# The input norm's squares: summed on TensorE one row at a time instead of in pairs made on VectorE

## The edit

TensorE now sums all eight squared rows by themselves, sixteen products instead of eight, and all before the first index tile. VectorE no longer adds pairs and no longer waits for ScalarE's squares. The first index weight tile is issued by ScalarE's queue right behind the parameters, and no longer by SyncE's queue behind the input. ScalarE executes a one-column Identity into a buffer as soon as the parameters have landed, ahead of its wait for the input.

```diff
@@ -278,7 +278,7 @@
         xg_even = sem("xg_even")
         xg_odd = sem("xg_odd")
         turn_rd = sem("turn_rd")
-        sq_pair = sem("sq_pair")
+        sq_odd = sem("sq_odd")
         sq_rd = sem("sq_rd")
         ssq_mm = sem("ssq_mm")
         first_rstd = sem("first_rstd")
@@ -391,7 +391,7 @@
             for i in range(4):
                 c = slice(i * 2 * NT, (i + 1) * 2 * NT)
                 eng.dma_start(regX[:, c], xT_d[:, c]).then_inc(x_in[i], 16)
-            load_tiles(eng, QI, range(CT))
+            load_tiles(eng, QI, range(1, CT))
             eng.dma_start(steps[:, :], steps_d).then_inc(steps_in, 16)
             eng.dma_start(pages[:, :, :], bass.AP(tensor=pages_d.tensor, offset=0, ap=[[4 * NPG // 2, 2], [0, HD], [1, 4 * NPG // 2]])).then_inc(const_in, 16)
             eng.dma_start(keyoff[:, :], keyoff_d).then_inc(const_in, 16)
@@ -505,7 +505,7 @@
                     gather(kidxT[1][:, b4, j * P:(j + 1) * P], ci_rows, row_i[:, b4, j:j + 1], kidx_in[1])
 
             eng.wait_ge(xg_even, KT // 2)
-            eng.wait_ge(sq_pair, KT // 2)
+            eng.wait_ge(sq_odd, KT // 2)
             index_keys(0, 4)
 
             def rope(t, out, parts=P):
@@ -573,8 +573,10 @@
                 return bank[e % 4]
 
             eng.dma_start(par[:, :], par_d).then_inc(par_in, 16)
+            load_tiles(eng, QI, range(1))
 
             eng.wait_ge(par_in, 16)
+            nc.scalar.activation(root_eps[:, :], par[:, 0:1], ACT.Identity)
             for k in range(0, KT, 2):
                 eng.wait_ge(x_in[k // 2], 16)
                 nc.scalar.activation(xgT[:, k, :], xT[:, k, :], ACT.Identity, scale=par[:, G_PRE_MIX + k:G_PRE_MIX + k + 1]).then_inc(xg_even, 1)
@@ -1023,9 +1025,7 @@
             for k in range(1, KT, 2):
                 eng.wait_ge(x_in[k // 2], 16)
                 vec.tensor_scalar(xgT[:, k, :], xT[:, k, :], par[:, G_PRE_MIX + k:G_PRE_MIX + k + 1], None, ALU.mult).then_inc(xg_odd, 1)
-                link(vec.tensor_tensor(hnT[:, k, :], xT[:, k, :], xT[:, k, :], ALU.mult))
-                eng.wait_ge(sq_even, k // 2 + 1)
-                vec.tensor_tensor(hnT[:, k, :], hnT[:, k, :], hnT[:, k - 1, :], ALU.add).then_inc(sq_pair, 1)
+                vec.tensor_tensor(hnT[:, k, :], xT[:, k, :], xT[:, k, :], ALU.mult).then_inc(sq_odd, 1)
 
             def inverse_rms(norm):
                 roots = roots_before(norm)
@@ -1534,19 +1534,18 @@
 
             eng.wait_ge(averager_rd, 1)
             def squares_in(first, last):
-                for i in range(first, last):
-                    eng.wait_ge(sq_pair, i + 1)
-                    mean_square("in", hnT, 2 * i + 1, first=1)
+                for k in range(first, last):
+                    eng.wait_ge(sq_odd if k % 2 else sq_even, k // 2 + 1)
+                    mean_square("in", hnT, k)
 
             def input_ready(k):
                 eng.wait_ge(xg_odd if k % 2 else xg_even, k // 2 + 1)
 
-            squares_in(0, 2)
+            squares_in(0, KT)
             for m in range(CT):
                 w = weights(QI, m)
                 if m == 0:
                     product(E_QI, 0, lambda k: w[:, k, :], xgT, ready=input_ready)
-                    squares_in(2, 4)
                     product(E_QI + 1, 1, lambda k: w[:, k, :], xgT)
                 else:
                     tile_product(E_QI + 2 * m, w, xgT)
```

## The computation

```python
def _rmsnorm(x, g):
    xf = x.astype(jnp.float32)
    y = xf * lax.rsqrt(jnp.mean(xf * xf, axis=-1, keepdims=True) + EPS)
    return (y * g.astype(jnp.float32)).astype(x.dtype)
...
    hn = _rmsnorm(x, g_pre_mix)
    xl, gate, q, k, v, qi, ki, wi = _split_proj(hn @ w_in)
    q = _rope(q.reshape(B, T, N_HEADS, HEAD_DIM), pos)
    k = _rope(k.reshape(B, T, N_HEADS, HEAD_DIM), pos)
    v = v.reshape(B, T, N_HEADS, HEAD_DIM)
    qi = _rope(qi.reshape(B, T, IDX_HEADS, IDX_DIM), pos)
    ki = _rope(ki[:, :, None, :], pos)[:, :, 0, :]
```

## The kernel as it stood

| what | value |
|---|---|
| time, median of 3 | 813.6 us (813.38, 817.75 and 813.6) |
| span of the profiled execution, first to last instruction | 814.0 us |
| mean granted TensorE clock in it | 0.988 of full speed |
| busy: TensorE, VectorE, ScalarE, GpSimd | 772.5, 513.2, 450.3, 100.9 us |
| share of the chain that ended last: TensorE, VectorE, ScalarE, transfers | 84%, 5%, 4%, 3% |
| first transfer of the input, issue to landing | 4.4 us |
| the parameters (norm weights and others), issue to landing | 3.9 us |
| VectorE's pair sum, 128 x 544; ScalarE's activation of 128 x 4 | 0.73 us; 0.20 us |
| the index key: GpSimd's rotation (three operations); ScalarE's two copies | 55.21 to 59.25 us; 59.28 to 60.58 us |

### Profiler output for the unedited kernel

How to read it: one execution, slowest core, us unless ns; L and a number is a source line. 1 busy time by engine, 2 the same in 40 slices (tenths; PEclk the granted TensorE clock), 3 DMA queues, 4 the chain that set the end, 5 groups by cost and what they waited for, 6 DMA issues and landing times.

```text
span 814.0 us, 17256 instructions
## 1 busy us (share of the span) xinstructions
PE 772.5 (95%) x6315; PEld 654.1 (80%) x6315; DVE 513.2 (63%) x984; ACT 450.3 (55%) x902; POOL 100.9 (12%) x113
## 2 busy tenths in 40 slices
PE   5997999999999998999999999999999999999994
PEld 4862577745776653469999999999999999999993
DVE  4638999999574436864878785444447755544444
ACT  4546555511386565766568787443347777633440
POOL 0797353300000001000000000000000100000000
PEclk9998999999999999999999999999999999999997
DMA  8454429999829999643135555555555655555451
GB/s 314 153 167 151 145 105 336 390 394 382 289 65 360 308 339 387 226 163 133 46 115 178 170 170 176 182 169 171 177 173 185 213 180 170 172 176 181 162 174 55
DMA packets 69792, 166.90 MB, mean 205 GB/s; under 512 B 8995, under 2 KB 14628, under 8 KB 69348
## 3 DMA queue, kind: packets, MB, share of 16 engines
q1 hardware_dynamic: 64484, 145.54, 52.6%
q10 hardware_dynamic: 2592, 10.59, 3.7%
q0 software_dynamic: 2656, 9.98, 3.3%
HBM read 161.40 MB, written 4.67 MB: 204 GB/s over the span
## 4 chain that ended last, share of the span: by engine, by line
PE 84%; DVE 5%; ACT 4%; DMA 3%; issue 3%; SPq 1%; DVEq 0%; ACTq 0%
PE bank L1950 48%; PE bank L1517 9%; PE bank L1757 5%; PE bank L1931 5%; PE bank L1627 3%; PE bank L1733 3%; PE bank L1662 3%; DMA regX<-in_cv 1%; DMA regQ<-in_ck 1%; PE bank L1855 1%; PE bank L1867 1%; DVE scp L1100 1%; PE bank L1600 1%; PE bank L1641 1%; PE bank L1880 1%
## 5 line engine op out<-in xcount | busy, mean ns | idle before, releaser
L1367 DVE TENSOR_TENSOR w_lo<-w_raw,w_hi 128x1024 fp32r<-128x1024 f32 x128 | 156.8, 1225 | 120.4 <-ACT w_hi L927 119.8
L927 ACT CAST w_hi<-w_raw 128x1024 fp32r<-128x1024 f32 x128 | 134.1, 1048 | 88.6 <-DMA w_raw<-in_w_mlp 88.6
L1950 PE MATMUL bank<-hn_hi,w_hi 128*128 128x272 f32 x512 | 148.0, 289 | 0.9 <-ACT regQ L909 0.9
L1950 PE MATMUL bank<-h_lo,w_hi 128*128 128x272 f32 x512 | 148.5, 290 | 0.0
L1950 PE MATMUL bank<-hn_hi,w_lo 128*128 128x272 f32 x512 | 148.1, 289 | 0.0
L1950 PE MATMUL bank<-h_hi,w_hi 128*128 128x272 f32 x512 | 147.7, 289 | 0.0
L1950 PE MATMUL bank<-h_hi,w_lo 128*128 128x272 f32 x512 | 147.6, 288 | 0.0
L1950 PE MATMUL bank<-hn_lo,w_hi 128*128 128x272 f32 x512 | 147.1, 287 | 0.0
L1950 PEld LDWEIGHTS bank<-hn_hi,w_hi 128*128 128x128 f32 x512 | 96.3, 188 | 1.2 <-ACT regQ L909 1.1
L1950 PEld LDWEIGHTS bank<-hn_lo,w_hi 128*128 128x128 f32 x512 | 96.4, 188 | 0.1
L1950 PEld LDWEIGHTS bank<-h_hi,w_hi 128*128 128x128 f32 x512 | 96.5, 188 | 0.0
(11 more groups left out here) (288 smaller groups left out, 1386.3 us busy)
## 6 DMA issues: line engine op xcount, KB each, us to landing
w_raw<-in_w_mlp SPq DMA_DIRECT2D x128, 512.0 KB, 3.4
arena<-in_ck SPq DMA_DIRECT2D x96, 256.0 KB, 5.3
arena<-in_cv SPq DMA_DIRECT2D x96, 256.0 KB, 4.4
regQ<-in_ck SPq DMA_DIRECT2D x32, 256.0 KB
regX<-in_cv SPq DMA_DIRECT2D x32, 256.0 KB, 4.1
wring<-in_w_in ACTq DMA_DIRECT2D x12, 512.0 KB, 5.9
wring<-in_w_in SPq DMA_DIRECT2D x8, 512.0 KB, 8.4
regX<-in_xT SPq DMA_DIRECT2D x4, 544.0 KB, 5.7
```

Of the source, the lines that this page charges most:

```text
L927: nc.scalar.copy(w_hi[n % 4][:, :], w_raw[n % 4][:, :]).then_inc(w_hi_rd, 1)
L1367: vec.tensor_tensor(w_lo[n % 4][:, :], w_raw[n % 4][:, :], w_hi[n % 4][:, :].bitcast(F32), ALU.subtract).then_inc(w_lo_rd, 1)
L1950: ins = pe.matmul(out, lhs[s][:, k * P:(k + 1) * P], rhs(k), start=(first and k == 0 and i == 0), stop=(last and k == KT - 1 and i == 2))
```

## Measured

New time over old: 1.0039, so close to no change.

| | before | changed |
|---|---|---|
| median, 21 runs each | 815.33 us (812.14 to 818.16) | 818.51 us (814.27 to 821.45) |
| ratio changed to before, 95% interval | | 1.0039 (1.0024 to 1.0054) |
| profiled execution, span | 814.0 us | 815.5 us (its own time 817.59 us) |

The change makes the kernel slower by about 3.2 us (2.0 to 4.4 us by the interval). So one trace is not enough here.

A forecast was written before the change was run, and what follows sets the result against it. TensorE was taken to bound the kernel: 2.6 us later at the second product, partly taken back at the 60 us wait, leaves 1.0 us; 813.6 + 1.0 = 814.6 us. Expected 814.5 us, between 813.0 and 816.2.

The forecast's parts named there:

- the direction: Whole kernel: slightly slower, 813.6 + 1.0 = 814.6 us; chances 0.02 faster, 0.93 within 0.5%, 0.05 slower.
- The start of the squares: Kernel start: ScalarE's first square ends near 7.5 instead of 7.81 us, TensorE starts near 7.7 instead of 8.78 us.
- the earlier weight tile would gain nothing: First index weight tile, at the start: loading it earlier gains nothing, since the squares now come first.
- The second product 2.6 us later: After 48 TensorE instructions (13.45 us), the second product begins at 21.15 instead of 18.55 us.
- The wait that takes some of it back: TensorE's 1.59 us wait until 60.63 us takes back some of 2.6 us; rotation and copies end at about 61.3.
- 1.0 us later, and what follows has little slack: Transposes after the wait at 60 us: TensorE free at 61.65, they start 1.0 us later, carried to the end.
- The base: Whole kernel: the time before the change, taken as 813.6 us, to which 1.0 us was added.

## Afterwards

### Why the prediction was wrong: the direction held, the size and the rest behind the wait did not

**The main cause.** The squares summed one row at a time give TensorE 16 more instructions at the start, 3.7 us at 0.23 us each, on the engine that sets the end. Kept alone, they cost as much as the whole change (818.9 us, ratio 1.0045, 1.0028 to 1.0063), and the early tile with the early table read, kept alone with the pair sums, cost nothing that can be measured (815.3 us, ratio 1.0000, 0.9983 to 1.0017). So the single squares are the cause, and the tile is not. The same amount of work in the old order, each pair sum averaged twice, went through to the end in full (820.7 us, ratio 1.0080, 1.0052 to 1.0108). In the change it does not go through as it stands: an earlier start and a wait that vanishes bring TensorE level with the kernel before at 60 us, and the loss arises again behind that, most of it with TensorE's half clock.

**The start of the squares.** The prediction had ScalarE read its table after the parameters had landed, at 4.64 us, and TensorE start at 7.7 us. The table was read at 1.65 us, ahead of that wait, and TensorE started at 6.41 instead of 8.78 us, which pays 2.4 of the 3.7 us. This step was too pessimistic by 1.3 us (its terms up to the Identity's end add up to 6.12, not 6.15 us, which changes nothing). That the earlier weight tile would gain nothing agrees with the 815.3 us; the second pair of rows, worked on only at 7.65 us, cost nothing, since TensorE had the first pair to work on.

**The second product 2.6 us later.** It came less late, and differently in each execution. At the index key's product (KW), some 29 us on, the four traces with the changed start show 44.69, 45.13, 45.94 and 46.28 us, the three with the start of before 44.22, 44.13 and 43.08 us (two of the four and two of the three have fillers, all of them behind this point): 1.7 us later on average, from 0.5 us in the first pair of traces to 3.2 us in the last. TensorE's first instructions run at about half the later rate (before the change eight took 3.97 us at 8.78 us, and eight 2.00 us at 16.71 us), and this phase differs from execution to execution: the same 32 squares took 9.12, 9.63, 10.01 and 10.53 us in four traces of that start. The Trainium skill's page "TensorE: Matmul & The Clock Gate" says in Part 1 that the clock's monitor runs on by itself and does not start anew with a kernel, so that the change to full clock falls differently in each run; the four durations fit that.

**The wait that takes some of it back.** It did, but not as the prediction had it. TensorE's wait of 1.59 us for the rotated index key at 60.63 us was gone after the change, and the transposes began at 59.36 us. With the attention's pauses (301 to 322 us) filled by products that nothing reads, a lateness of 1.81 us at KW (45.94 against 44.13) had shrunk to 0.03 us at the transposes (60.60 against 60.57). The prediction let GpSimd's rotation move later with the key's copies, to an end at 61.3 us for ScalarE's copies behind it (61.2 by its own terms). But before the change the rotation stood 1.9 us behind those copies (53.29 and 55.21 us), since GpSimd was busy from 23.20 us on, when VectorE, behind the norm's root, had released it. With all squares in front the root came earlier, GpSimd began at 21.18 us, and the copies ended at 59.20 instead of 60.58 us. In the kernel with each pair sum averaged twice the root came later, and the wait stayed (1.59 us).

**The step that failed: "1.0 us later, and what follows has little slack".** The prediction carried a lateness of 1.0 us at the transposes to the end as it stood, and put nothing for the clock behind them. The lateness there was about nothing on average (59.36 to 60.95 us in four traces of the changed start, 59.52 to 60.63 in three of the old one), and the time was lost behind it. With the wait, TensorE's half clock (1.2 of 2.4 GHz) came at 62 to 70 us (granted 0.61), among the index scores, where ScalarE and VectorE set the pace; the first key products at 79.8 us ran at full clock and took 3.82 us. Without it TensorE kept 2.4 GHz nearly to 78 us and lost it at 78 to 84 us (granted 0.73), where it sets the pace itself: the same products took 5.40 us. From the transposes to the next query tile TensorE needed 22.5 to 23.0 us in all four traces of kernels with the wait, the one with the pair sums averaged twice among them, and 23.8 to 23.9 us in all four without it (kernels with fillers at 60 to 79 us left aside, since those set the pace of the index scores themselves). That the wait itself places the half clock is inferred from these eight traces; no run took it away alone. So about 0.9 us was given away 20 us behind the wait, and in the pair with the attention filled another 0.9 us was lost on the way through the key products, where TensorE waited 2.0 instead of 1.5 us for the keys' transfers: 0.97 us late at 83.5 us, 1.8 us at the attention's start (305.8 against 304.0), 1.5 us in the medians (821.64 against 820.15).

**What stays open.** That 1.5 us is about half of the 3.2 us (2.0 to 4.4) measured at first, and close to the 1.8 us (0.5 to 3.1) of the second measurement of the same kernel (ratio 1.0022, 1.0006 to 1.0038). The rest would lie in the attention. In two traces of the changed kernel the clock granted between 316 and 328 us was 0.72 and 0.57, in the kernel before 0.86, and that is where their spans grew, by 1.4 and 3.7 us; the trace of the squares alone had 0.86 there, like before. The timed executions tell more than these traces. Take (1 - mean granted clock) x span as the time that TensorE lost to the half clock, an estimate: it is 8.6 us on average in 33 executions of the changed kernel and 9.2 us in 59 of the kernel before; with the attention's pauses filled it is 6.2 and 8.2 us (6 each). So the filling took 2.5 us of half clock from the one and 1.0 us from the other: in the attention the changed kernel loses on average some 1.4 us more, about what is missing. The estimate is rough, since the clock is recorded to 0.001, which is 0.8 us. Why the half clock lasts longer there after the change the runs do not show. And with TensorE's gaps between 60 and 79 us filled, the changed kernel was even 2.75 us faster than the kernel before with the same fillers (816.03 against 818.78 us), at a better mean clock (0.9935 against 0.9909, 2.1 us by the same estimate): so a change that moves these stretches can weigh as much as the added work.

**The base.** The prediction started from 813.6 us, the median of 3 executions; 21 gave 815.33 us. Of the 4.0 us between 814.5 and 818.51 us, 1.7 us are that. Even from the old base, 813.6 x 1.0039 = 816.8 us lies above the predicted 816.2 us: the range was too narrow for a kernel whose executions spread by 6 us.

### What to carry to other kernels

Work moved to the engine that sets the end has to be paid by an earlier start there: here 3.7 us of products were put against 2.4 us of start, and relieving VectorE paid only as far as it let TensorE start earlier (8.00 instead of 8.78 us with the squares changed alone). A wait on that engine takes up lateness only if what it waits for does not move with the lateness: the wait of 1.6 us took up none of 3.8 us when the root moved too, and vanished when the root came earlier. And look at what comes behind the wait before counting it as free: here the traces with the pause had the half clock where other engines set the pace, those without it where TensorE did. Where one kernel's executions spread by 6 us, take a difference of 1 to 3 us from many timed executions and several traces, not from two spans, and see first where in that spread each trace lies.

### What the runs showed of the hardware that was not expected

Much of the spread between executions went with one stretch. With TensorE's pauses at 301 to 322 us filled, the granted clock there was 1.00 and the times of the kernel before lay within 1.9 us of each other (6 executions), instead of 4.4 us (11 executions on the same chip). The price was 5 us (820.15 against 815.21 us): TensorE was then busy for the whole of 300 to 328 us, instead of 23.3 of 28 us.

ScalarE's table read of 1.28 us stood ahead of a wait in one kernel (1.65 us, before the parameters had landed) and behind the input's landing in the other (5.22 us), where ScalarE's queue also issued a weight tile ahead of it and a one-column activation stood ahead of the input's. With neither of the two and the squares changed alone it stood at 5.26 us; which of the two moved it no run separates.
